# A hybrid decoder step on one core: an own ring slot for the modulation weights, loads issued in the order in which slots come free, an earlier request for the scan's states, and squares first behind the scan

**Profiler page.** The page is one execution under the profiler, slowest core; times in us unless marked ns, Lnnn a source line. Parts: engine busy times, 40 slices in busy tenths (PEclk is TensorE's granted clock), DMA queues, the critical chain, the costliest instruction groups (busy, mean ns, idle before and its releaser), DMA issues.

```text
span 2062.2 us, 36541 instructions
## 1 busy us (share of the span) xinstructions
PE 1853.7 (90%) x14721; PEld 1465.9 (71%) x14721; DVE 991.3 (48%) x1987; ACT 267.5 (13%) x669; POOL 292.2 (14%) x458
## 2 busy tenths in 40 slices
PE   7599999999999999997999989989979987777774
PEld 3167777776799989996776758979867665555552
DVE  3136757566554456772665554455233332222324
ACT  1010000001310111211222220012121100000002
POOL 1032432415100000000111110020011111111111
PEclk9899999999999999998999989999979999999997
DMA  9984755553575657745554346575279999999994
GB/s 378 392 300 164 258 185 185 188 175 112 195 256 189 216 202 276 252 129 175 181 149 147 121 154 230 189 230 180 81 278 422 421 421 424 423 419 412 401 359 169
DMA packets 243978, 517.64 MB, mean 251 GB/s; under 512 B 18079, under 2 KB 208731, under 8 KB 213715
## 3 DMA queue, kind: packets, MB, share of 16 engines
q1 hardware_dynamic: 233053, 499.47, 66.2%
q0 software_dynamic: 10784, 16.21, 2.2%
HBM read 501.06 MB, written 39.51 MB: 262 GB/s over the span
## 4 chain that ended last, share of the span: by engine, by line
PE 74%; DMA 21%; DVE 2%; issue 1%; ACT 1%; SPq 0%; POOL 0%; DVEq 0%; POOLq 0%; ACTq 0%
PE bank L1458 26%; PE bank L1405 22%; DMA ring<-in_w_exp_down 13%; PE bank L1713 6%; DMA ring<-in_w_ada 4%; PE bank L1995 4%; PE bank L2018 3%; PE bank L1433 3%; PE bank L1699 1%; PE bank L1728 1%; PE bank L1745 1%; DMA work<-in_state_ssm 1%; PE bank L1980 1%; PE bank L1706 1%; DMA work<-y_rows 0%
## 5 line engine op out<-in xcount | busy, mean ns | idle before, releaser
L1405 PE MATMUL bank<-hT,ring 128*128 128x288 f32 x1664 | 409.4, 409 | 3.1 <-DVE hT L2190 3.1
L1405 PEld LDWEIGHTS bank<-hT,ring 128*128 128x128 f32 x1664 | 317.7, 191 | 97.0 <-issue 9.3
L1458 PEld LDWEIGHTS bank<-work,ring 128*128 128x128 f32 x1904 | 236.5, 191 | 14.3 <-issue 7.7
L1458 PE MATMUL bank<-work,ring 128*128 128x144 f32 x1904 | 240.6, 288 | 5.4 <-DMA ring<-in_w_ssd_out 5.4
L1458 PE MATMUL bank<-hT,ring 128*128 128x144 f32 x1312 | 172.0, 289 | 0.0
L1458 PEld LDWEIGHTS bank<-hT,ring 128*128 128x128 f32 x1312 | 165.8, 192 | 7.9 <-issue 7.7
L1458 PE MATMUL bank<-xT,ring 128*128 128x144 f32 x1152 | 147.5, 287 | 0.0
L1458 PEld LDWEIGHTS bank<-xT,ring 128*128 128x128 f32 x1152 | 144.1, 191 | 0.0
L1995 PE MATMUL bank<-work 128*64 128x128 f32 x2048 | 121.3, 279 | 25.2 <-DMA work<-in_w_exp_up 13.9
L1995 PE MATMUL bank<-ring,work 128*64 128x128 f32 x2048 | 118.6, 275 | 26.7 <-DMA ring<-in_w_exp_gate 13.1
L2018 PE MATMUL bank<-ring,work 128*64 128x512 f32 x512 | 116.9, 598 | 28.4 <-DMA ring<-in_w_exp_down 25.7
(11 more groups left out here) (450 smaller groups left out, 1909.0 us busy)
## 6 DMA issues: line engine op xcount, KB each, us to landing
ring<-in_w_in SPq DMA_DIRECT2D x52, 2048.0 KB, 9.4
ring<-in_w_ada SPq DMA_DIRECT2D x48, 2048.0 KB, 12.0
ring<-in_w_exp_down SPq DMA_DIRECT2D x32, 2048.0 KB, 27.8
work<-in_w_exp_gate SPq DMA_DIRECT2D x16, 2048.0 KB, 27.9
work<-in_w_exp_up SPq DMA_DIRECT2D x16, 2048.0 KB, 27.9
ring<-in_w_exp_gate SPq DMA_DIRECT2D x16, 2048.0 KB, 27.6
ring<-in_w_exp_up SPq DMA_DIRECT2D x16, 2048.0 KB, 27.8
ring<-in_w_conf_out SPq DMA_DIRECT2D x8, 2048.0 KB, 9.6
```

The lines of the kernel that those rows point to most:

```text
L1405: mm = nc.tensor.matmul(bank[b][:, 0:T], ring[:, s, kk, j * P:(j + 1) * P], rhs[:, kk], start=(kk == 0), stop=(kk == KC - 1))
L1458: mm = nc.tensor.matmul(bank_[:, HT * q:HT * (q + 1)], weights(kk), right(kk), start=first and kk == 0, stop=last and kk == HK - 1, skip_g ...
```

**Timings so far.**

| what | before |
| --- | --- |
| time, median of 3 (lowest to highest) | 2058.85 us (2058.4 to 2064.85) |
| profiled execution: its time, its span | 2064.39 us, 2062.2 us |
| TensorE matmul busy | 1853.7 us (90%) |
| VectorE, GpSimd, ScalarE busy | 991.3, 292.2, 267.5 us |
| chain that ended last | PE 74%, DMA 21%, DVE 2% |
| chain, DMA of `w_exp_down` into the ring | 13% |
| a 2 MB load of `w_in`, `w_ada`: median from issue to landing | 9.4 us, 12.0 us |
| one "p" unit of seven products; one "a" unit (timeline) | 13.92 us; 1.83 us |

**Reference program.**

```python
mod = silu(c) @ w_ada + b_ada                      # six segments of 2048: shift, scale, gate, twice
h = rmsnorm(x) * (1 + sc1) + sh1
z, xbc, dt, glu, gate_ssd, gate_conf = split(h @ w_in)
# branch A: conv4 + silu on xbc, chunked scan over state_ssm, * silu(z), grouped rmsnorm, @ w_ssd_out
# branch B: GLU, conv31, layernorm, silu, @ w_conf_out
x = x + g1 * ((sigmoid(gate_ssd) * A + sigmoid(gate_conf) * B) @ w_o)
x = x + g2 * moe(rmsnorm(x) * (1 + sc2) + sh2)     # 32 experts of width 256, two for each token
y = rmsnorm(x)
```

**Patch.**

1. In the SHORT phases "a" units always take slot 2 and "p" units alternate between slots 0 and 1 (over 0 to 2 in phases without "a"). The order of units in so becomes strictly alternating.
2. Each phase's loads are issued in the order in which the former holders of their slots are used (ISSUE).
3. The two first states of the scan are loaded before the first loads of gs, which follow in the order in which their slots come free.
4. Behind glu, the turning of the last segment of modulation rows (`owed`) and the turning of the convolution's tail rows move behind the first unit of z1.
5. Behind the scan, the sums of squares come before the first "a" unit of so, not after it, and the broadcast of the roots comes one unit earlier.

```diff
-SO_UNITS = "aapapapapapppaap"
+SO_UNITS = "apapapapapapapap"
 def ring_plan():
...
+        for u, kind in enumerate(units):
+            if name not in SHORT:
+                s = u % RING
+            elif kind == "a":
+                s = RING - 2
+            else:
+                s = turn % (RING - 2 if "a" in units else RING - 1)
+                turn += 1
...
+    issue = {name: sorted(range(len(units)), key=lambda u: where.get(plan[name, u][2], -1)) for name, units in PHASES}
...
-                for u in range(first, len(UNITS[name]) if last is None else last):
+                for n, u in enumerate(ISSUE[name][first:last]):
                     if between:
-                        between(u)
+                        between(first + n)
                     unit(name, u)
...
-            stream("z1", last=RING)
+            stream("z1", last=RING - 1)
             sp.wait_ge(S["tail_rows"], 4)
...
-                if u == 5:
+                if u == 4:
                     sp.wait_ge(S["vsamp_ready"], 1)
...
-            for u in range(RING):
-                if u == 2:
-                    sp.wait_ge(S["xtail_out"], 32)
-                    sp.wait_ge(S["xbc_ready"], XC + 2)
-                    load_state(0)
-                    load_state(1)
-                if u == RING - 1:
-                    sp.wait_ge(S["joined"], ORDER["z2", 3] + 1)
+            sp.wait_ge(S["xtail_out"], 32)
+            sp.wait_ge(S["xbc_ready"], XC + 2)
+            load_state(0)
+            load_state(1)
+            early = [u for u in range(RING - 1)]
+            for u in sorted(early, key=lambda u: list(PLAN).index(PLAN["gs", u][2])):
                 unit("gs", u)
+            sp.wait_ge(S["joined"], ORDER["z2", 3] + 1)
+            unit("gs", RING - 1)
...
             def z1_unit(n):
                 if n == 0:
                     z1_silu(0)
+                if n == 1:
                     square(vb, sq_ln, ("centred", 1))
-                if n == 1:
+                    ac.wait_ge(S["tail_out"], 128)
+                    ac.wait_ge(S["out_done"], 16)
                     z1_silu(1)
...
-                if owed is not None and name in ("ada", "glu"):
+                if owed is not None and name == "ada":
                     turn(owed)
...
             def conv_sums(u):
+                if u == 1:
+                    for j in range(2):
+                        pe.wait_ge(bank_free[j], use("glu", j, 2 * GLU_N - 1))
+                    for q in range(4):
+                        fill("tail", 4 + q)
...
-            project("z1", hT, before=conv_sums)
+            project("z1", hT, before=conv_sums, owed=owed)
...
             def group_sums(u):
-                if u == 1:
+                if u == 0:
                     fill("gn", 5)
-                    for k in range(4):
-                        for q in range(G - 1):
-                            pe.wait_ge(S["gsq_pool"], q + 1)
+                    for q in range(G - 1):
+                        pe.wait_ge(S["gsq_pool"], q + 1)
+                        for k in range(4):
...
-                if u == 2:
+                if u == 1:
                     pe.wait_ge(S["grs_ready"], 2)
```

More of the change, by code:

```diff
@@ L80, in ring_plan @@
 def ring_plan():
-    plan, held, at = {}, {}, 0
+    plan, held, turn = {}, {}, 0
     for name, units in PHASES:
[L84 to L96, removed]
+        if name not in SHORT:
+            turn = 0
+        for u, kind in enumerate(units):
+            if name not in SHORT:
+                s = u % RING
[4 more added lines that the diff above has]
+                turn += 1
+            h = held.setdefault(s, [])
+            plan[name, u] = (s, len(h), h[-1] if h else None)
+            h.append((name, u))
+    where = {unit: n for n, unit in enumerate(plan)}
+    issue = {name: sorted(range(len(units)), key=lambda u: where.get(plan[name, u][2], -1)) for name, units in PHASES}
+    return plan, {s: len(h) for s, h in held.items()}, {s: h[-1] for s, h in held.items()}, issue
+PLAN, HELD, LAST, ISSUE = ring_plan()
 class Count:
@@ L135 @@
     ("n1", {7: 1}), ("seg0", {4: 0, 6: 1}), ("cst", {0: 4, 1: 4, 2: 4, 3: 4}), ("seg1", {5: 0, 7: 1}),
-    ("glu", phase_uses("glu")), ("seg2", {4: 0, 5: 1}), ("tail", {4: 1, 5: 1, 6: 1, 7: 1}),
-    ("ln", {6: 2}), ("z1", phase_uses("z1")), ("lnsq", {5: 2}), ("dt", {6: 2}),
+    ("glu", phase_uses("glu")), ("seg2", {4: 0, 5: 1}), ("z1", phase_uses("z1")), ("tail", {4: 1, 5: 1, 6: 1, 7: 1}),
+    ("ln", {6: 2}), ("lnsq", {5: 2}), ("dt", {6: 2}),
     ("co", phase_uses("co")), ("seg3", {4: 0, 5: 1}), ("cum", {7: 1}), ("turned", {6: 1}), ("sst", {4: 1, 5: 1}), ("xbc", phase_uses("xbc")),
@@ L456, in hybrid_step @@
         assert au == 6 * SEG
-        SLOT_OF = [(4, 5, 2), (0, 1, 3)]
+        SLOT_OF = [(4, 5, 0), (1, 3, 2)]
         def eslot(s):
@@ L585, in step_weights @@
                     sp.dma_start(wdt, w_in[:, :, DT0:DT0 + H], allow_slow_non_contiguous=True).then_inc(S["wdt_loaded"], 16)
-            stream("z1", first=RING, between=step_weights)
+            stream("z1", first=RING - 1, between=step_weights)
             stream("co")
@@ L623, in _ @@
                     u = c // 2
-                    unit(*(("gs", RING + u) if u < RING else ("so", u - RING)))
+                    unit(*(("gs", RING + u) if u < RING else ("so", ISSUE["so"][u - RING])))
                 if c + 2 < KC:
@@ L653, in _ @@
             for e, part in ((0, 2), (1, 0), (1, 1), (1, 2)):
-                if part == 2 and e == 1:
+                if SLOT_OF[e][part] == RING - 1:
                     sp.wait_ge(S["joined"], len(SEVEN))
@@ L1036, in to_buffer @@
                 return on_unit
[L1038 to L1047, removed]
+            owed_glu = walk("glu", glu_gate)
             z1_silu = to_buffer("z1", zb, ACT.Silu)
@@ L1074, in z1_unit, with tail_to_rows @@
                     z1_silu(2)
-            walk("z1", z1_unit)
+            def tail_to_rows(u):
+                if u != 1:
+                    return
+                for q in range(4):
+                    ac.wait_ge(bank_ready[4 + q], use("tail", 4 + q))
+                    act.mark(ac.activation(tailrow[0:CK - 1 + NS, 512 * q:512 * q + 512], bank[4 + q][0:CK - 1 + NS], ACT.Copy))
+                    act.wait(ac)
+                    ac.sem_inc(bank_free[4 + q], 1)
+                    ac.sem_inc(S["tail_rows"], 1)
+            walk("z1", z1_unit, before=tail_to_rows, owed=owed_glu)
             ac.wait_ge(S["small_loaded"], 80)
@@ L1562, in _ @@
             project("ada", before=between_ada_units)
-            project("glu", hT, rhs_ready=[("hs_ready", lambda q: q), ("hd_ready", lambda q: min(4 * q, KC // 2)),
+            owed = project("glu", hT, rhs_ready=[("hs_ready", lambda q: q), ("hd_ready", lambda q: min(4 * q, KC // 2)),
                                           ("h_ready", lambda q: 4 * q - KC // 2)])
[L1567 to L1573, removed]
-            def conv_sums(u):
+            def conv_sums(u):
+                if u == 1:
+                    for j in range(2):
+                        pe.wait_ge(bank_free[j], use("glu", j, 2 * GLU_N - 1))
+                    for q in range(4):
+                        fill("tail", 4 + q)
+                        for n in range(4):
+                            mm = nc.tensor.transpose(bank[4 + q][0:CK - 1 + NS, n * P:(n + 1) * P], utail[:, 4 * q + n], ident[:])
+                        mm.then_inc(bank_ready[4 + q], 1)
                 if u == 2:
```

**Outcome.** Faster: a run takes 1.0% less time than it did.

The changed kernel takes 2040.82 us (median of 4 runs, 2037.59 to 2043.43) against 2060.8 us of the kernel before (4 runs, 2058.4 to 2064.85): a ratio of 0.990, 95% interval 0.9875 to 0.9926, some 20 us. The profiled execution has a span of 2041.0 us.

A forecast was written before the change was run, and what follows sets the result against it. The prediction took TensorE to bound the kernel up to the experts, and loads behind. Its gains summed to 21.5 us, less 2 us for new short waits: 2058.85 - 19.5 = 2039 us, within 2030 to 2049 us.

The forecast's parts named there:

- TensorE bounds the kernel up to the experts: Before the experts TensorE is busy nearly without a break; the experts are bound by loads, but savings pass to the end.
- The wait of 11.1 us for the states: At the scan's start: states asked for at about 933.2 us, not 954.25, land in time; 9.5 us counted.
- 1 to 2 us stay as a wait for the first weights of the scan: At the scan's start: the last unit of z2 holds slot 0 of gs, so its load starts only with the scan.
- The 1.5 us that I added for matmuls that would no longer run slow: At the scan's start: 1.5 us more gained on matmuls that ran slow after the wait for the states.
- The wait of 5.4 us for the output weights: In so, the wait for w_ssd_out: strict alternation ends it, 6 us gained with some slow matmuls behind it.
- crowded slots: In so: named with two "a" units as the origin of the 5.4 us wait for w_ssd_out.
- Squares ahead of the modulation unit: Behind the scan: first projection starts near 1223, not 1228.3 us; one 1.83 us "a" unit only moves; 3.5 us gained.
- From glu to z1: Wait of 2.55 us goes, 1.96 us for ScalarE only moves, an "a" load stands behind dt weights; 1 us net.
- 2 us for new short waits: In phases with two slots for "p" units: new short waits take 2 us back from the gain.
- The strongest way to slower: Landing plus VectorE's sums overrun 24 "p" units of z1, co, xbc by 1.5 us: 36 us more, 2073 us; slower 0.03.

**Why the prediction was right.**

I had forecast 2039 us, within 2030 to 2049 us; measured are 2040.82 us against 2060.8 us. The main cause is that loads which TensorE needed were asked for too late at two places. At the scan's start the first weights stood at the head of the one queue of loads until the last unit of the phase before was done, and the states stood behind them, though their memory was free 21 us sooner: 10.5 of the 21.2 us between the two profiled spans. In the projection behind the scan two short modulation units of 1.83 us followed each other before a long one, whose slot had been held by the unit just ahead of them; its load took 8.9 us, of which the two covered 3.7: 6.6 us. With these two places alone edited in the kernel before, it took 2050.67 us, a ratio of 0.9931 (0.9909 to 0.9953) where the whole change has 0.990: about 14 of the 20 us by time. By stages 10.7 and 6.6 us went there, and 4.2 us came on in the scan's other heads.

**Step by step.**

- TensorE bounds the kernel up to the experts, and a saving there passes through: held. From the first expert to the end it is 537.5 us before and 537.6 after.
- The wait of 11.1 us for the states goes, and 1 to 2 us stay as a wait for the first weights of the scan: the first part held, the second was 0.2 us (the slot that I named for it had the same last holder before the change). The 1.5 us that I added for matmuls that would no longer run slow did not come: the first 32 matmuls of the scan took 9.71 us before and 10.04 after, where 8.03 is the time at full clock. Forecast 11 us, measured 10.5: two errors cancel, and that is luck. I had given all of it to the place of the states in the queue. That place alone does give it: with the states first and the weight loads in their old order the first head lost 11.3 us. But it is not the only way: with the states put back behind the scan's sorted weights only 4.9 us of waiting returned, so sorting the weight loads by the time at which their slots free gave 6.4 of the 10.5 us by itself.
- The wait of 5.4 us for the output weights goes by strict alternation, 6 us with its slow matmuls: it was 6.6. I named crowded slots as a second cause; they were none. With the order of units alone changed in the old slots the stage lost the same 6.6 us.
- Squares ahead of the modulation unit, 3.5 us net: 2.7. The stage from the scan's end is 17.1 us before and 12.6 after, less 1.83 us for the unit that was moved. It is 12.6 in all four traces that have this part and 15.9 to 17.1 in the four that don't, so the part is worth 1.4 to 2.7 us, the most against the one trace of the kernel before; it was not run alone.
- From glu to z1, 1 us net: 3 us. The stage to z1's first sums lost 4.5 us, and 1.5 us came back as the wait for a modulation load that now stands behind the slow load of the dt weights; I had counted only the one idle spell of 2.55 us. Part of the 4.5 us is the clock of this one trace: twelve transposes behind the wait for ScalarE took 2.77 us before and 1.50 here, but 1.71 to 2.75 in the other three traces with this part. There the stage took 23.7 us, where it took 26.6 before and 22.1 here, and with own slots the wait for the load was 0.3 and 0.6 us, which leaves 2.3 to 2.6 us. This part was not run alone either.
- 2 us for new short waits with two slots for the long units: 1.2 us, of which 0.8 us is one wait for ScalarE in the first unit of co. The strongest way to slower, loads that overrun a unit in 24 places, did not happen at all. Together these five parts are 21.6 us; the other stages moved by up to 1.4 us each, 0.4 us the other way in sum.

**What the title of the change promised and didn't give.** The own ring slot for modulation units shows no gain here. With all units sharing three slots again, and everything else as changed, the kernel took 2034.43 us. In both kernels the slot that frees last also stands at the head of the experts' loads. With these alone put in the order in which their slots come free, the changed kernel took 2038.12 us, which is not clear of the scatter; in the trace TensorE waited 4.8 us less for the rows of h.

**What stays open.** The scan's other 15 heads took between 224.1 and 231.3 us in the eight traces, with the same instructions and mean granted clocks of 0.98 down to 0.96; this scatter is as large as the smaller parts of the change. So those parts are told from their stages, and not from times. The granted clock of the first head differs too, 1.00 with shared slots and 0.75 with own ones in the changed kernel. Behind the wait of 1.9 us for ScalarE, TensorE ran at the higher level in three of five traces with shared slots and in none of three with own slots. So shared slots don't ensure it; whether own slots prevent it, three traces don't tell.

**What to carry to other kernels.**

In a queue that one engine issues in order, sort the loads by when their memory comes free: one load whose slot frees last holds up all behind it, and the cost shows at another tensor (here the states, with 11.1 us, and the rows of h, with 4.8 us). Before giving a kind of unit a buffer of its own, look for the place where two short units follow each other ahead of a long one; the order of the list may do it alone. And where an idle spell on the bounding engine goes, price the matmuls behind it by both clock levels, not by the faster one.

**What the runs showed of the hardware that I had not expected.**

At the scan's start TensorE waits 1.9 us for ScalarE in every trace; what it runs at behind that wait is not the same. The first two transposes behind it, in the kernel before and in that kernel with only the order of units behind the scan changed, which up to here runs the same instructions:

```profile
954.49 0.69 PE L1681 MATMUL bank<-ident,work 128*128 128x128 f32 x2
```

```profile
950.92 0.44 PE L1681 MATMUL bank<-ident,work 128*128 128x128 f32 x2
```

One ran at the lower level, 1.2 GHz (granted clock 0.50), and one at the higher, 2.4 GHz (1.00), after the same idle time. The Trainium skill's page "TensorE: Matmul & The Clock Gate" (Part 1, on the clock gate) says that the same kernel shows different numbers of slow matmuls at its start from run to run; these two traces show the like in the middle of the kernel.

And writes of 1 MB of rows that were in flight beside four loads of weights of 2 MB took 11.3 us to land (the median of two), and 4.3 us when those had landed ahead of them; TensorE saw it as 4.8 us more of waiting at the first expert.
